# Half loads, interleaved first key units and moved turns in a hybrid decoder layer on eight cores

**Trace summary.** The page is one execution under the profiler, slowest core; times in us unless marked ns, Lnnn a source line. Parts: engine busy times, 40 slices in busy tenths (PEclk is TensorE's granted clock), DMA queues, the critical chain, the costliest instruction groups (busy, mean ns, idle before and its releaser), DMA issues.

```text
span 303.0 us, 4454 instructions; the slowest of 8 cores (300.5 to 303.0 us)
## 1 busy us (share of the span) xinstructions
PE 287.9 (95%) x1652; PEld 242.0 (80%) x1652; DVE 246.2 (81%) x367; ACT 174.9 (58%) x253; POOL 98.4 (32%) x87
## 2 busy tenths in 40 slices
PE   8689999999999999999998999999999999999990
PEld 8477997757887888888996888978888888888880
DVE  1567984799999999999947768768999888988946
ACT  3566835764555251723079879088778877777710
POOL 1051029994079964410119784330000000000001
PEclk9999999999999999999999999999999999999996
DMA  6999927004940224950077249999999999999401
GB/s 155 305 326 262 264 80 210 1 3 165 296 163 2 61 77 132 316 180 0 2 277 278 70 147 270 312 327 349 328 315 348 296 330 329 329 344 299 195 0 69
DMA packets 17749, 62.21 MB, mean 205 GB/s; under 512 B 2240, under 2 KB 2496, under 8 KB 17728
## 3 DMA queue, kind: packets, MB, share of 16 engines
q1 hardware_dynamic: 17728, 61.93, 63.5%
HBM read 61.40 MB, written 0.52 MB: 204 GB/s over the span
## 4 chain that ended last, share of the span: by engine, by line
PE 80%; DVE 6%; DMA 5%; POOL 3%; issue 3%; ACT 2%; SPq 1%; DVEq 0%; POOLq 0%; ACTq 0%
PE banks L627 25%; PE banks L578 11%; PE banks L580 11%; PE banks L579 11%; PE banks L681 5%; DMA raw_b<-xs 3%; PE banks L776 3%; PE banks L763 2%; PE banks L624 2%; DMA raw<-wstream 2%; DVE scores L1275 1%; PE banks L652 1%; PE banks L697 1%; PE banks L638 1%; PE banks L701 1%
## 5 line engine op out<-in xcount | busy, mean ns | idle before, releaser
L627 PE MATMUL banks<-w_hi,x_hi 128*128 128x512 f32 x144 | 57.3, 399 | 3.1 <-DVE x_lo L453 1.7
L627 PE MATMUL banks<-w_hi,x_lo 128*128 128x512 f32 x144 | 57.4, 399 | 0.0
L627 PE MATMUL banks<-w_lo,x_hi 128*128 128x512 f32 x144 | 56.6, 393 | 0.0
L446 ACT ACTIVATE w_hi<-raw 128x1024 fp32r<-128x1024 f32 (+2 forms) x55 | 54.4, 1027 | 2.6 <-PE banks L627 2.1
L455 DVE TENSOR_TENSOR w_lo<-raw,w_hi 128x1024 fp32r<-128x1024 f32 (+2 forms) x42 | 51.5, 1263 | 2.8 <-ACT w_hi L446 2.5
L1288 DVE TENSOR_SCALAR_CACHE_REDUCE mask<-scores,small 128x1024 bf16<-128x1024 f32 x31 | 39.6, 1279 | 1.0
L455 POOL TENSOR_TENSOR w_lo<-raw,w_hi 128x1024 fp32r<-128x1024 f32 x13 | 31.0, 2407 | 19.1 <-ACT w_hi L446 15.3
L1152 POOL TENSOR_TENSOR small<-small 128x1 f32<-128x1 f32 x4 | 3.6, 911 | 102.7 <-DVE small L1385 101.5
L578 PE MATMUL banks<-w_hi,x_hi 128*128 128x512 f32 x88 | 35.6, 405 | 0.7 <-DVE x_lo L1409 0.7
L627 PEld LDWEIGHTS banks<-w_hi,x_hi 128*128 128x128 f32 x144 | 27.1, 188 | 10.3 <-DVE x_lo L453 2.0
L580 PE MATMUL banks<-w_hi,x_lo 128*128 128x512 f32 x88 | 34.6, 393 | 0.0
(11 more groups left out here) (175 smaller groups left out, 579.2 us busy)
## 6 DMA issues: line engine op xcount, KB each, us to landing
raw<-wstream SPq DMA_DIRECT2D x61, 512.0 KB, 10.6
raw_b<-wstream SPq DMA_DIRECT2D x21, 512.0 KB, 13.2
raw_s<-wstream SPq DMA_DIRECT2D x16, 512.0 KB, 12.2
raw_b<-xs SPq DMA_DIRECT2D x5, 512.0 KB, 8.8
raw<-wqi SPq DMA_DIRECT2D x4, 520.0 KB, 9.0
raw_s<-xs SPq DMA_DIRECT2D x2, 512.0 KB, 11.2
gains<-norms SPq DMA_DIRECT2D x2, 512.0 KB, 17.5
conv_x<-conv_in SPq DMA_DIRECT2D x1, 520.0 KB, 8.4
```

The costliest lines, as they stand in the source:

```text
L446: act.activation(high, whole, ACT.Copy).then_inc(w_high, 1)
L627: mm = pe.matmul(dst, row, part, start=first, stop=last)
```

**Starting point.**

| | us |
|---|---|
| time, median of 3 | 306.35 (305.35 to 307.29) |
| profiled execution: time | 304.85 |
| its span on the slowest core | 303.0 |
| TensorE matmul busy | 287.9 (95%) |
| VectorE busy | 246.2 (81%) |
| ScalarE busy | 174.9 (58%) |
| GpSimd busy | 98.4 (32%) |
| DMA read | 61.40 MB, 204 GB/s over the span |

**Task.**

```python
proj = x @ w_in                        # x: 1024 x 1024, float32
q, k, v, qi, ki, wi, gate_b, gate_c, h = split(proj)
q, k, qi, ki = rope(q), rope(k), rope(qi), rope(ki)
# sparse attention, 8 heads of 64; the indexer picks 256 keys for each query row
score = sum_h(wi_h * relu(qi_h @ ki.T))            # causal
sel = top_k(score, 256)
attn = softmax(q @ k[sel].T / 8) @ v[sel]
conv = gate_b * causal_dwconv3(gate_c * h)
mixed = concat(rms_norm(attn), rms_norm(conv)) * gains
x = layer_norm(alpha * x + mixed @ w_out)
x = layer_norm(alpha * x + (silu(x @ w_gate) * (x @ w_up)) @ w_down)
```

**Change tried.**

- The chunks of `x0`, `x1` and `k0` to `k3` are loaded as twelve halves in a list of their own, each half with its own semaphore; their high and low parts are made half by half in the same order.
- Units `k0` and `k1` are computed in step, contraction step by contraction step, in the order of `OPENING_STEPS`.
- `k0` is turned inside unit `qi` instead of inside `k2`; its high and low parts are made later accordingly.
- Row blocks 5 to 7 are loaded into three new raw buffers instead of reused ones.
- The index dots stand four to five products apart in `k4`, `k5` and `k6`, instead of three.
- The squares for both RMS norms are added up from four tiles to one by two additions (on GpSimd for the convolution, on VectorE for the attention) before TensorE sums over partitions.
- Warm transposes: 40 instead of 44 at the start, 24 instead of 36 before the first layer norm, none instead of 8 after its turns. One `gate/up` low part moves from GpSimd to VectorE.
- The last scaling and store are in three pieces (512, 256, 256 columns) instead of two.

```diff
+STORES = [slice(0, 512), slice(512, 768), slice(768, 1024)]
-WARM_START, WARM_NORM, WARM_X1 = 44, 36, 8
-AHEAD, POOL_GU = 5, 5
+WARM_START, WARM_NORM = 40, 24
+AHEAD, POOL_GU = 5, 4
...
-    names = [("k", 0), ("x", 0), ("k", 1), ("k", 2), ("k", 3), ("x", 1), ("x", 2), ("ki", 0)]
+    names = [("k", 0), ("k", 1), ("x", 0), ("k", 2), ("x", 1), ("k", 3), ("ki", 0), ("x", 2)]
...
+OPENING = [(AT[kind, i], half) for kind, i, half in
+           (("x", 0, 0), ("k", 0, 0), ("k", 0, 1), ("x", 1, 0), ("k", 1, 0), ("k", 1, 1), ("x", 0, 1), ("k", 2, 0),
+            ("k", 2, 1), ("x", 1, 1), ("k", 3, 0), ("k", 3, 1))]
+OPENING_STEPS = [(0, 0), (0, 1), (1, 0), (1, 1), (0, 2), (1, 2), (0, 3), (1, 3), (0, 4), (0, 5), (1, 4), (1, 5),
+                 (0, 6), (1, 6), (0, 7), (1, 7)]
...
-EARLY = {("k", 3): 0, ("x", 1): 1, ("x", 2): 2, ("ki", 0): 3, ("x", 3): 4, ("x", 4): 5, ("x", 5): 0, ("x", 6): 1,
-         ("x", 7): 2}
+EARLY = {("k", 3): 0, ("x", 1): 1, ("x", 2): 2, ("ki", 0): 3, ("x", 3): 4, ("x", 4): 5, ("x", 5): 8, ("x", 6): 9,
+         ("x", 7): 10}
...
+        def opening_high(act, c, half):
+            loaded, made = ((first_loaded[FIRST.index(c)], first_high), (w_loaded[RAW_SLOT[c]], w_high))[half]
+            act.wait_ge(loaded, 16)
+            act.activation(halves_of(c, parts(c)[0])[half], halves_of(c, raw_of(c))[half], ACT.Copy).then_inc(made, 1)
...
         def unit_tile(name):
-            return raw_unit[TURN[name] % 3][:]
+            return raw_unit[{"k0": 0, "k1": 1, "k2": 2, "qi": 0}.get(name, (TURN[name] + 2) % 3)][:]
...
-            for c in range(AT["k", 3]):
-                load(c)
-            low_made(sp, AT["k", 0])
-            for c in range(AT["k", 3], AT["x", 2]):
-                load(c)
+            for c, half in OPENING:
+                kind, i = NAMES[c]
+                cut = slice(half * CHUNK // 2, (half + 1) * CHUNK // 2)
+                src = xs[i] if kind == "x" else wstream[W_ROW[c]]
+                loaded = w_loaded[RAW_SLOT[c]] if half else first_loaded[FIRST.index(c)]
+                sp.dma_start(raw[RAW_SLOT[c]][:, cut], src[:, cut]).then_inc(loaded, 16)
+            for c in range(AT["ki", 0], AT["x", 3]):
+                load(c)
...
-            project("k0")
-            project("k1")
+            for b, k in OPENING_STEPS:
+                project(f"k{b}", steps=[k])
             index_keys(0)
-            project("k2", {14: turns["k0"]})
+            project("k2")
...
-            project("qi")
+            project("qi", {6: turns["k0"]})
             project("k3", {21: turns["qi"]})
-            project("k4", {17: turns["k1"], 18: dot[0:1], 21: dot[1:2]})
-            project("k5", {0: dot[2:3], 3: dot[3:4], 6: dot[4:5], 8: turns["k2"], 9: dot[5:6], 12: dot[6:7], 15: dot[7:8]})
+            project("k4", {17: turns["k1"], 18: dot[0:1], 22: dot[1:2]})
+            project("k5", {2: dot[2:3], 7: dot[3:4], 8: turns["k2"], 12: dot[4:5], 16: dot[5:6], 21: dot[6:7]})
-            project("k6", {4: [lambda: project("q", steps=halves[0])], 8: turns["k3"]})
+            project("k6", {2: dot[7:8], 4: [lambda: project("q", steps=halves[0])], 8: turns["k3"]})
...
             def attention_squares():
-                pe.wait_ge(o_squared, 1)
-                for c in range(CT):
-                    mm = pe.matmul(ps[:, 2, 0:2], o_square[:, c, :], ones, start=(c == 0), stop=(c == CT - 1))
-                mm.then_inc(o_summed, 1)
+                pe.wait_ge(o_folded, 1)
+                pe.matmul(ps[:, 2, 0:2], o_square[:, 0, :], ones, start=True, stop=True).then_inc(o_summed, 1)
...
-                            keep_clock(WARM_X1, 6)
...
             lows(AT["wo", 6] + 1)
+            pool.wait_ge(squared, 1)
+            link(pool.tensor_tensor(tapped[:, 0:2, :], tapped[:, 0:2, :], tapped[:, 2:4, :], ALU.add))
+            pool.tensor_tensor(tapped[:, 0, :], tapped[:, 0, :], tapped[:, 1, :], ALU.add).then_inc(conv_folded, 1)
...
+            dve.wait_ge(o_squared, 1)
+            link(dve.tensor_tensor(o_square[:, 0:2, :], o_square[:, 0:2, :], o_square[:, 2:4, :], ALU.add))
+            dve.tensor_tensor(o_square[:, 0, :], o_square[:, 0, :], o_square[:, 1, :], ALU.add).then_inc(o_folded, 1)
             lows(FIRST_GU + 2)
...
-            for cut, step in zip(halves, steps):
+            for cut, step in zip(STORES, (steps[0], steps[1], steps[1])):
                 scaled(cut, step)
```

More of the change, by code:

```diff
@@ L67 @@
 ]
-RAW0, RAW1, RAW3, RAW4 = 4, 4, 4, 4
+RAW0, RAW1, RAW3, RAW4, RAW5 = 4, 4, 4, 4, 3
 RING, RING_FFN = 6, 10
-WARM_START, WARM_NORM, WARM_X1 = 44, 36, 8
-AHEAD, POOL_GU = 5, 5
+WARM_START, WARM_NORM = 40, 24
+AHEAD, POOL_GU = 5, 4
 def stream():
-    names = [("k", 0), ("x", 0), ("k", 1), ("k", 2), ("k", 3), ("x", 1), ("x", 2), ("ki", 0)]
+    names = [("k", 0), ("k", 1), ("x", 0), ("k", 2), ("x", 1), ("k", 3), ("ki", 0), ("x", 2)]
     names += [("x", b) for b in range(3, NB)] + [("qi", i) for i in range(4)]
@@ L95 @@
 HIGH_RANK = {c: n for n, c in enumerate(SPLIT)}
-FIRST = [c for c in SPLIT if NAMES[c][0] == "k" or NAMES[c] in (("x", 0), ("x", 1))]
+OPENING = [(AT[kind, i], half) for kind, i, half in
[3 more added lines that the diff above has]
+                 (0, 6), (1, 6), (0, 7), (1, 7)]
+FIRST = [c for c, half in OPENING if half == 0]
 IN_RING = [c for c in SPLIT if NAMES[c][0] not in ("x", "ki") and NAMES[c] not in (("qi", 0), ("qi", 1))]
@@ L323, in build @@
         raw += [at(f"raw_s{n}", (SC, SC + 4 * KB, X + 56 * KB, X + 60 * KB)[n], [P, CHUNK], F32) for n in range(RAW4)]
+        raw += [at(f"raw_x{n}", (OW, OW + 4 * KB, KH + 4 * KB)[n], [P, CHUNK], F32) for n in range(RAW5)]
         def cols(first, n, dtype=F32):
@@ L351, in build @@
         w_loaded = [sem(f"w_loaded{s}") for s in range(len(raw))]
+        first_loaded = [sem(f"first_loaded{n}") for n in range(len(FIRST))]
         first_high, first_low = sem("first_high"), sem("first_low")
@@ L368, in build @@
         gate_out, conv_done = sem("gate_out"), sem("conv_done")
-        squared, conv_mean, conv_rooted = sem("squared"), sem("conv_mean"), sem("conv_rooted")
+        squared, conv_folded, conv_mean, conv_rooted = sem("squared"), sem("conv_folded"), sem("conv_mean"), sem("conv_rooted")
         conv_hi, conv_lo = sem("conv_hi"), sem("conv_lo")
@@ L376, in build @@
         rinv_ready, rinv_spread, rinv_copied = sem("rinv_ready"), sem("rinv_spread"), sem("rinv_copied")
-        o_squared, o_summed, o_mean, o_rooted = sem("o_squared"), sem("o_summed"), sem("o_mean"), sem("o_rooted")
+        o_squared, o_folded, o_summed, o_mean, o_rooted = sem("o_squared"), sem("o_folded"), sem("o_summed"), sem("o_mean"), sem("o_rooted")
         mixed, mine_scaled = sem("mixed"), sem("mine_scaled")
@@ L442, in take_high, with opening_low @@
             high, low, whole = *parts(c), raw_of(c)
-            if c in FIRST:
-                (first, high), (whole_first, whole) = halves_of(c, high), halves_of(c, whole)
-                act.activation(first, whole_first, ACT.Copy).then_inc(first_high, 1)
             act.activation(high, whole, ACT.Copy).then_inc(w_high, 1)
+        def opening_high(act, c, half):
+            loaded, made = ((first_loaded[FIRST.index(c)], first_high), (w_loaded[RAW_SLOT[c]], w_high))[half]
+            act.wait_ge(loaded, 16)
+            act.activation(halves_of(c, parts(c)[0])[half], halves_of(c, raw_of(c))[half], ACT.Copy).then_inc(made, 1)
         def take_low(engine, c, done):
             high, low, whole = *parts(c), raw_of(c)
[L450 to L453, removed]
             engine.wait_ge(w_high, HIGH_RANK[c] + 1)
             engine.tensor_tensor(low, whole, high.bitcast(F32), ALU.subtract).then_inc(done, 1)
+        def opening_low(dve, c, half):
+            if half:
+                dve.wait_ge(w_high, HIGH_RANK[c] + 1)
+            else:
+                dve.wait_ge(first_high, FIRST.index(c) + 1)
+            high, low, whole = (halves_of(c, t)[half] for t in (*parts(c), raw_of(c)))
+            dve.tensor_tensor(low, whole, high.bitcast(F32), ALU.subtract).then_inc(low_dve if half else first_low, 1)
         def unit_tile(name):
-            return raw_unit[TURN[name] % 3][:]
+            return raw_unit[{"k0": 0, "k1": 1, "k2": 2, "qi": 0}.get(name, (TURN[name] + 2) % 3)][:]
         def unit_banks(name):
@@ L545, in _ @@
             sp.dma_start(sin_all[:], rope_all[1]).then_inc(rope_loaded, 16)
-            for c in range(AT["x", 2], AT["q", 0]):
+            for c in range(AT["x", 3], AT["q", 0]):
                 load(c)
@@ L569, in _ @@
                 sp.dma_start(gains[:, n, :], norms[n:n + 1, :].to_broadcast([P, DM])).then_inc(norms_loaded, 16)
[L570 to L573, removed]
+            for n, cut in enumerate(STORES):
+                sp.wait_ge(finished, n + 1)
+                sp.dma_start(out[:, cut], y2[:, cut]).then_inc(stored, 16)
+            sp.wait_ge(stored, 16 * len(STORES))
         @block.tensor
@@ L790, in attention_squares @@
```

(31 more changed lines are left out.)

**Effect.** New time over old: 0.990, so faster.

The changed kernel takes 302.38 us (median of 4 runs, 301.52 to 302.77) against 306.69 us (median of 4, 305.35 to 307.29): ratio 0.990, 95% interval 0.986 to 0.994. The two medians differ by 4.3 us where 6.5 were forecast; their quotient, 0.986, lies at the lower end of that interval, and a ratio of 0.990 is a gain of some 3.2 us. The time itself lies within the range of the prediction.

What follows compares the result with a forecast made beforehand. TensorE, busy 95% of the span, was taken to bound the kernel. The terms were summed to 7.65 us, less 1.1 us for risks: a 6.5 us gain, 299.8 us, range 296.8 to 303.0.

Steps and rivals of the forecast that it cites:

- the opening: First units up to the index keys: half loads and shared weight halves remove stalls, index keys near 19.4, gain 4.0 us.
- the dots: Index dots among the key-unit products: wider spacing removes bare waits of 0.31 and 0.30 us, about 1.3 us to win.
- the norm: First norm: with 24 warm transposes instead of 36, the turns of z1 start some 1.3 us sooner.
- the store: End of the kernel: splitting the last store gives 0.1 us.
- The late loads of the query weights: Query unit: loads may come late for its weights; part of 1.1 us taken off together with the top-k search.
- the top-k search would slip behind TensorE: Top-k search on VectorE ends later relative to TensorE, against about 3 us slack; part of the 1.1 us taken off.
- Squares: Sums of squares for both norms: eight passes become two; gain 0.75 us at the convolution, 0.5 us at the attention.

**Why the prediction came out too large.**

The forecast was a gain of 6.5 us, to 299.8 us. The measured time is 302.38 us, 4.3 us less than before by the medians (ratio 0.990, 0.986 to 0.994), and the traces show 2.2 us on the mean of the cores. The direction was right. The step that failed is the first and largest term, the opening, put at 4.0 us: 0.5 us of it were left when unit k3 started. Besides, the terms for the dots and for the norm came out at half their size, and the one for the store had the wrong sign. The terms as they were written down (4.0, 1.3, 0.75, 0.5, 1.3 and 0.1) add up to 7.95 us and not to the 7.65 that the prediction used, so its own terms would have given 6.85 us.

**The main cause: the opening's gain ends at a load.** The units k0 to k3 are the keys of four row blocks, and qi, the index queries, stands between k2 and k3. In either kernel the stream of loads up to the last index-query chunk is the same 8.9 MB: twelve loads of 512 KB, four of 520 KB, one of 256 KB and two of 128 KB. From 10 to 38 us the DMA engines are busy at a share of 0.95 to 1.00 before (core 0) and 0.98 to 1.03 after (core 7). ScalarE finished its copy of that chunk at 36.5 us before and at 38.1 us after (means of eight cores). Before, unit qi ran from 35.7 us and needed the chunk only in its last quarter, so it took 5.7 us without a stall. After, it starts at 33.7 us, waits for the chunk and takes 7.3 us. So 2.0 us won by the start of qi are 0.5 us at its end. The load was issued 7 to 8 us earlier than before (15.0 to 16.4 us instead of 22.0 to 24.1) and still landed 1.6 us later on the mean (37.0 instead of 35.4). With only half of the last two index-query chunks loaded, and nothing else changed, qi took 6.2 us and the kernel 300.75 us instead of 302.38; the same halving in the kernel before brought nothing (ratio 1.002). How much of the gain is lost varies with when the load lands: in two other traces with the same opening and whole chunks, qi took 6.6 and 6.35 us. And the kernel before with the opening and the late turn of k0 alone took 304.16 us in its one run, beside 303.67 to 305.18 us of the kernel before in the same session.

**The opening was sized at 4.0 us; it was 1.6 us at the index keys.** The prediction read the first product (9.84) and the start of the index keys (23.50) from the slowest core, core 0, and took almost the whole difference to an ideal of full speed. On the mean of the cores the index keys started at 22.2 us, and with the change at 20.6 rather than 19.4. The first product came at 8.5 and not 7.8. Two things were missed: that one core's stalls are not all cores', and that the loads themselves slow down. In the first 10 us the three kernels with the old opening (the kernel before, that kernel with two index-query chunks halved, and with the squares and transposes alone) moved 205, 211 and 216 GB/s on the mean of the cores; four kernels with the twelve half loads moved 164 to 174. The mean hides a spread: in the changed kernel cores 1 and 2 moved 213 and 202, the six others 152 to 172.

**The late loads of the query weights were named as a risk, but only as a share of 1.1 us.** In the traced execution they took 1.1 us in qi (7.3 us instead of 6.2 with the two chunks halved) and another 0.8 us from k3 to the convolution, where the first dots came 0.7 us later. The other risk named, that the top-k search would slip behind TensorE, did not come: the stretch to the first turn of probabilities is 14.3 us in both.

**The turn of k0 inside qi was not costed at all.** It is not a detail. With the opening but the turn left in k2 the kernel was 1.2% slower than before: TensorE stood 3.40 us at the turn on the slowest core, as k0, computed in step with k1, is finished later and GpSimd had not rotated it; behind that wait the granted clock was 0.66 from 30 to 35 us, which cost another 1.6 us.

**Dots: 1.3 us forecast, 0.5 measured.** With the old places put back in the changed kernel, the stretch from k3 to the convolution went from 99.7 to 100.1 us. What is missing is the late load once more: with two index-query chunks halved, the same stretch took 98.9 us with the new places and 100.1 us with the old ones (in the kernel before). So the 1.3 us were there to win, and 0.8 of them went with the first dots that came late.

**Squares: right.** 1.25 us forecast, 1.1 us measured from the first turn of probabilities to the warm transposes.

**Norm: 1.3 us forecast, 0.65 measured.** The 12 warm transposes taken away ahead of the norm's output z1 would have been worth that only if z1 stood ready. VectorE has the folds and the same rows to do and did not move up as far as TensorE: counted from the first turn of probabilities, its first tile of z1 starts at 38.0 us instead of 38.6, where TensorE's warm transposes start 1.1 us earlier. TensorE now waits 0.42 us for z1 on core 7. Squares and norm together gave 1.8 us of the 2.55 that were forecast. Taking away the 8 behind the turns started the next stage 1.0 us earlier and lengthened it by 1.0 us up to its first hidden tile: the transposes had stood in time that TensorE would have waited for the low parts of x1.

**The store in three pieces: forecast 0.1 us less, measured 0.4 us more.** TensorE's end to the end of the span took 7.56 to 7.85 us on the mean in the three kernels with three stores and 7.39 to 7.52 us in the five with two. The end of the timeline before (core 0) and after (core 7), the scalings on VectorE and the issues of the stores, shows one part of it:

```profile
298.97 1.41 DVE L1403 SCALAR_TENSOR_TENSOR y<-y,small,gains 128x512 f32<-128x512 f32 x2
299.75 1.01 SPq L572 DMA_DIRECT2D out_rows<-y  x2
```

```profile
296.39 1.54 DVE L1426 SCALAR_TENSOR_TENSOR y<-y,small,gains 128x512 f32<-128x512 f32 x3
297.16 1.31 SPq L589 DMA_DIRECT2D out_rows<-y  x3
```

The three scalings take 0.13 us more than the two, and the issues of the stores 0.3 us more from the first to the last. What of it the third issue alone costs was not tried.

**The other 2 us: a core of the kernel before that falls behind in its opening.** The medians differ by 4.3 us and the traces by 2.2. From k3 on all cores of the kernel before took 260.0 to 260.2 us in the trace, so the differences between them arise in the opening. One kept trace shows how large they can be: an execution of 306.25 us, in the range of the four timed runs, of the kernel before with the two index-query chunks halved, whose opening is otherwise the same. On core 4 TensorE waited 2.84 us for the low part of a key weight whose load was late; behind that wait its granted clock was 0.66 from 15 to 20 us:

```profile
15.22 0.47 PE L629 MATMUL banks<-w_hi,x_hi 128*128 128x512 f32 x1 [2.84 <-DVE w_lo L453]
```

```profile
core 4: us, PE busy (x) PEld busy (x) DVE busy (x) ACT busy (x) POOL busy (x), PEclk, DMA share, GB/s
10.00:15.00 5.00, 2.38 (x10) 1.42 (x8) 1.90 (x4) 1.62 (x3) 0.00 (x0) 1.00 0.95 268
15.00:20.00 5.00, 4.78 (x14) 3.81 (x15) 3.24 (x6) 2.60 (x5) 0.00 (x0) 0.66 1.02 333
20.00:25.00 5.00, 5.00 (x24) 4.04 (x23) 3.71 (x3) 2.72 (x4) 4.38 (x4) 1.00 0.77 244
```

Core 1 did the same (a wait of 2.62 us, clock 0.67 from 15 to 20 us). These two took 304.4 and 303.9 us, the six others 300.6 to 302.4. Of the fourteen runs of the kernel before beside the experiments, the three above 306 us each have a slowest core of 304.5 to 304.8 us, and in each some core has a mean granted clock of 0.986 or 0.987; in the eleven others the slowest core took 301.6 to 303.4 us. That the four timed runs owe their 2 us to the same is an inference, as their cores are not on record. As far as it holds, part of the 4.3 us is not what the prediction had reckoned with, and was luck.

**What to carry to other kernels.**

When a stage is moved up, look for the next load that it runs into: with the DMA engines busy throughout, issuing the load 7 to 8 us earlier did not make it land earlier, and half a megabyte less to load took the wait away. Read a stall that you want to remove on all cores, not on the slowest, and cost every unit whose inputs come from another engine at its new, earlier time. Warm transposes that fill a wait cost nothing and their removal brings nothing; find what the wait is for first. And look at the granted clock behind each wait of TensorE on every core: some waits in the opening (3.40 us, 2.84 us) were followed by a low clock and cost more than their own length.

**What the runs showed of the hardware.**

Half loads of 256 KB with rows of 2 KB moved 164 to 174 GB/s on the mean of the cores in the first 10 us, where 512 KB loads with rows of 4 KB moved 205 to 216 GB/s; from 10 to 30 us both were at 304 to 331 GB/s. Which of the smaller rows, the larger number of loads or their order is to blame was not separated, and small rows alone do not do it: with the same half loads two cores of the changed kernel moved 202 and 213 GB/s. The Trainium skill, in "DMA: Bandwidth & Descriptors", section "Bandwidth", advises loads of 1 MiB and more for three quarters of peak, from loads issued from GpSimd on a single core. The direction of the means agrees, though the gap was seen only in the first 10 us.

A two-input subtraction of 128x128 on VectorE, 0.29 us by itself, took 1.98 us while GpSimd ran a 2.46 us subtraction with two inputs. "GPSIMD Engine Reference" of the Trainium skill, section "Specifications", names this contention: GpSimd's interfaces to SBUF are shared with VectorE, for instructions with two SBUF inputs too. The trace agrees: with GpSimd idle there, TensorE's wait for the low part fell from 1.41 to 0.32 us. In the kernel before, too, a subtraction of 128x128 beside GpSimd's took 1.38 us.

In the two profiled executions that are compared, the clock had no part: over the whole span it was 0.991 to 0.996 before and 0.991 to 0.995 after, of the level of 2.4 GHz, with 24 warm transposes ahead of the norm as with 36, and from 5 to 60 us it was 1.00 on every core of both. In five of the six experiments' traces one or two cores ran for a part of the opening at the lower level, 1.2 GHz, each time behind waits of TensorE. With the opening and the turn left in k2, core 3 waited 3.40 us and core 0 waited 1.93 us. In the kernel before with halved chunks it was core 4 after 2.84 us and core 1 after 2.62 us. With the opening and the late turn, core 5 had waited 1.70 us and its clock was 0.68 from 10 to 15 us. What the low clock cost can be read in the kernel with the turn left in k2: from the turn to the index queries cores 0 and 3 took 10.0 us, the others 8.4 to 8.8. Not every wait brought it: core 5 of that kernel waited 2.80 us and stayed at 1.00.
